# Earlier posts, claims named on ScalarE, and V gathers from place 46 in a decoder block on eight cores

### Which function is being tuned?

```python
def _peer_chunk(xc, w_peer_q, sub_keys_1, sub_keys_2, expert_u, expert_v):
    ...
    v1, i1 = lax.top_k(s1, TOPK)
    v2, i2 = lax.top_k(s2, TOPK)
    cand = (v1[..., :, None] + v2[..., None, :]).reshape(C, PEER_HEADS, TOPK * TOPK)
    cidx = (i1[..., :, None] * N_KEYS + i2[..., None, :]).reshape(C, PEER_HEADS, TOPK * TOPK)
    best, pos = lax.top_k(cand, TOPK)
    eidx = jnp.take_along_axis(cidx, pos, axis=-1).reshape(C, PEER_HEADS * TOPK)
    g = jax.nn.softmax(best, axis=-1).reshape(C, PEER_HEADS * TOPK)
    u = expert_u[eidx]
    h = jnp.einsum('cd,ced->ce', xc, u, preferred_element_type=jnp.float32)
    a = (jax.nn.gelu(h, approximate=False) * g).astype(xc.dtype)
    return jnp.einsum('ce,ced->cd', a, expert_v[eidx])
```

### What was edited?

Three things are done. The products of one-hots and slot numbers (`claims`) are made by 16 activations of 128x128 on ScalarE in place of one 128x2048 product on VectorE, in each of four units. The V tiles begin at place 46 of the gather order, and alternate with U tiles until the U tiles are all issued. On VectorE the table, the look-ups, the decision, and the first phase of posts stand earlier among the dots: the posts follow 34 dots in place of 43. On ScalarE the first GELU follows the look-ups.

```diff
--- before.py
+++ after.py
@@ -94,6 +94,7 @@
 SPAN = PICKED // PHASES
 LOTS = 4
 LOT = T // LOTS
+ALONE = 46
 ABSENT = 1 << 20
 N_EXP = NKEY * NKEY
 
@@ -114,10 +115,11 @@
 
     u = [[("u", unit, k) for k in range(TOPK)] for unit in range(UNITS)]
     v = [[("v", unit, k) for k in range(TOPK)] for unit in range(UNITS)]
-    seq = u[0] + u[1] + u[2]
-    for k in range(TOPK):
-        seq += [u[3][k], v[0][k]]
-    return seq + v[1] + v[2] + v[3]
+    all_u, all_v = sum(u, []), sum(v, [])
+    seq = all_u[:ALONE]
+    for i in range(PICKED - ALONE):
+        seq += [all_v[i], all_u[ALONE + i]]
+    return seq + all_v[PICKED - ALONE:]
 
 
 TILES = _tiles()
@@ -306,8 +308,8 @@
         gathered = [sem(f"gathered{i}") for i in range(RING)]
         w_used, u_used, v_used = sem("w_used"), sem("u_used"), sem("v_used")
 
-        first_ready, claims_ready, claimed, sums_out, table_ready = (
-            sem("first_ready"), sem("claims_ready"), sem("claimed"), sem("sums_out"), sem("table_ready"))
+        first_ready, second_ready, claims_ready, claimed, sums_out, table_ready = (
+            sem("first_ready"), sem("second_ready"), sem("claims_ready"), sem("claimed"), sem("sums_out"), sem("table_ready"))
         first_turned, first_t_ready, looked, look_cut, look_read = (
             sem("first_turned"), sem("first_t_ready"), sem("looked"), sem("look_cut"), sem("look_read"))
         expert_v_ready, owner_ready, owner_turned, hot_p_ready = (sem("expert_v_ready"), sem("owner_ready"),
@@ -942,6 +944,16 @@
                 act.wait_ge(u_used, TOPK * unit + TOPK)
                 act.activation(hid_g[:, unit, :], hid[:, unit, :], ACT.Gelu).then_inc(gelu_done, 1)
 
+            def name_claims(unit):
+
+                act.wait_ge(second_ready, unit + 1)
+                if unit:
+                    act.wait_ge(claimed, unit)
+                for k in range(TOPK):
+                    c = K_SLOT + TOPK * unit + k
+                    m = act.activation(claims[:, k, :], hot_b[unit][:, k, :], ACT.Copy, scale=con[:, c:c + 1])
+                m.then_inc(claims_ready, 1)
+
             def claims_out(unit):
 
                 act.wait_ge(claimed, unit + 1)
@@ -949,6 +961,7 @@
 
             def first_out(unit):
 
+                name_claims(unit)
                 claims_out(unit)
                 for group in range(GROUPS):
                     act.wait_ge(first_turned, GROUPS * unit + group + 1)
@@ -989,9 +1002,9 @@
             first_out(2)
             unit_exp(3)
             first_out(3)
-            unit_gelu(0)
             for n in range(UNITS * GROUPS):
                 sum_up(n)
+            unit_gelu(0)
             unit_gelu(1)
             for lot in range(LOTS):
                 spread_out(0, lot)
@@ -1275,18 +1288,12 @@
                 return dve.tensor_tensor(dst[:, :, :], con[:, K_COUNT:K_COUNT + NKEY].unsqueeze(1).to_broadcast([P, TOPK, NKEY]),
                                          half_id[:, unit, half, :].unsqueeze(2).to_broadcast([P, TOPK, NKEY]), ALU.is_equal)
 
-            def names(unit):
-
-                return con[:, K_SLOT + TOPK * unit:K_SLOT + TOPK * unit + TOPK]
-
             def claim(unit):
 
                 if unit:
                     dve.wait_ge(first_turned, GROUPS * unit)
                 one_hot(hot_a, unit, 0).then_inc(first_ready, 1)
-                link(one_hot(hot_b[unit], unit, 1))
-                dve.tensor_tensor(claims[:, :, :], hot_b[unit][:, :, :], names(unit).unsqueeze(2).to_broadcast([P, TOPK, NKEY]),
-                                  ALU.mult).then_inc(claims_ready, 1)
+                one_hot(hot_b[unit], unit, 1).then_inc(second_ready, 1)
 
             def merge(unit):
 
@@ -1386,39 +1393,42 @@
             merge(0)
             weigh(1)
             dve.wait_ge(x2_ready, 4)
-            hidden(0, 0, 8)
+            hidden(0, 0, 6)
             choose(2)
             merge(1)
             claim(2)
             weigh(2)
-            hidden(0, 8, 16)
+            hidden(0, 6, 10)
             choose(3)
             claim(3)
             merge(2)
             weigh(3)
-            hidden(1, 0, 4)
+            hidden(0, 10, 13)
             merge(3)
             make_table()
-            hidden(1, 4, 5)
+            hidden(0, 13, 14)
             for n in range(UNITS * GROUPS):
                 cut(n)
-                if n < 11:
-                    hidden(1, 5 + n, 6 + n)
-                elif n < 15:
-                    hidden(2, n - 11, n - 10)
-            hidden(2, 4, 5)
+                if n < 2:
+                    hidden(0, 14 + n, 15 + n)
+                elif n < 13:
+                    hidden(1, n - 2, n - 1)
+            hidden(1, 11, 12)
             decide()
-            hidden(2, 5, 7)
+            hidden(1, 12, 13)
             name_owners()
             hot_owners(0)
-            hidden(2, 7, 9)
+            hidden(1, 13, 14)
             hot_owners(1)
+            mask_owners(0)
+            hidden(1, 14, 16)
+            hidden(2, 0, 1)
             weigh_slots(0)
-            hidden(2, 9, 11)
-            mask_owners(0)
+            hidden(2, 1, 2)
             make_posts(0)
+            hidden(2, 2, 8)
             mask_owners(1)
-            hidden(2, 11, 16)
+            hidden(2, 8, 16)
             hidden(3, 0, 16)
             weigh_slots(1)
             make_posts(1)
```

### What does the profiler show before the change?

How to read it: one execution, slowest core, us unless ns; L and a number is a source line. 1 busy time by engine, 2 the same in 40 slices (tenths; PEclk the granted TensorE clock), 3 DMA queues, 4 the chain that set the end, 5 groups by cost and what they waited for, 6 DMA issues and landing times.

```text
span 732.2 us, 6767 instructions; the slowest of 8 cores (724.8 to 732.2 us)
## 1 busy us (share of the span) xinstructions
PE 483.2 (66%) x2776; PEld 198.5 (27%) x2776; DVE 328.5 (45%) x483; ACT 90.6 (12%) x278; POOL 188.8 (26%) x135
## 2 busy tenths in 40 slices
PE   3799998998666766597924043330585579986574
PEld 0122333333111212255613042220531124521111
DVE  0500596412000100239989999999995431000002
ACT  0000011542000010012110022430000000100000
POOL 0000000000000000005583523348488843343100
PEclk9999999999999999898965665555586789999998
DMA  9999999999999999999999999998499999999991
GB/s 259 337 339 338 344 344 333 340 342 332 340 342 336 347 342 337 334 341 343 340 329 344 338 333 330 343 337 291 162 292 345 338 341 313 343 337 340 319 326 58
DMA packets 35221, 235.57 MB, mean 322 GB/s; under 512 B 5904, under 2 KB 6160, under 8 KB 6708
## 3 DMA queue, kind: packets, MB, share of 16 engines
q0 software_dynamic: 18432, 119.05, 48.3%
q1 hardware_dynamic: 16758, 116.09, 46.8%
HBM read 249.78 MB, written 0.52 MB: 342 GB/s over the span
## 4 chain that ended last, share of the span: by engine, by line
DMA 48%; DVE 29%; PE 14%; POOL 4%; issue 3%; SPq 1%; ACT 0%; DVEq 0%; POOLq 0%
DMA ring<-weights 30%; DMA ring<-exp_v,expert_v 15%; DVE ring L1377 11%; PE sc L810 5%; DMA ring<-exp_u,expert 3%; PE z L450 3%; DVE prod L1109 2%; DVE uc L1110 2%; POOL ring L420 2%; PE z L766 2%; POOL ring L416 1%; DVE z L1311 1%; DVE hot_p L1338 1%; PE z L500 1%; DVE claims L1288 1%
## 5 line engine op out<-in xcount | busy, mean ns | idle before, releaser
L416 POOL DMA_INDIRECT ring<-exp_u,expert x64 | 101.9, 1591 | 296.2 <-DVE expert L1264 210.3
L810 PE MATMUL sc<-ring,spread 128*64 128x512 f32 x512 | 132.2, 655 | 48.8 <-DMA ring<-exp_v,expert_v 47.9
L1377 DVE SCALAR_TENSOR_TENSOR ring<-ring,x 128x2048 f32<-128x2048 f32 x64 | 144.5, 2289 | 26.9 <-DMA ring<-exp_u,expert 26.6
L420 POOL DMA_INDIRECT ring<-exp_v,expert_v x64 | 85.4, 1334 | 82.6 <-PE sc L810 56.3
L450 PE MATMUL z<-ring,xT 128*64 128x512 f32 x384 | 90.3, 601 | 20.3 <-DMA ring<-weights 20.3
L810 PEld LDWEIGHTS sc<-ring,spread 128*64 128x64 f32 x512 | 35.4, 145 | 140.9 <-DMA ring<-exp_v,expert_v 86.9
L706 PE MATMUL sc<-claims,hot_a 128*128 128x128 f32 x128 | 21.6, 347 | 52.2 <-issue 48.1
L1187 DVE BATCH_NORM_STATS2 bank_stat<-sc 128x6 f32<-128x512 f32 x2 | 1.4, 699 | 117.8 <-PE sc L810 117.7
L450 PEld LDWEIGHTS z<-ring,xT 128*64 128x64 f32 x384 | 24.8, 136 | 72.0 <-issue 37.0
L450 PE MATMUL z<-ring,mT 128*64 128x512 f32 x128 | 31.0, 604 | 16.9 <-DMA ring<-weights 16.2
L731 PE MATMUL z<-table,hot_at 128*128 128x128 bf16 x128 | 16.3, 310 | 31.3 <-ACT z L963 25.4
(11 more groups left out here) (251 smaller groups left out, 481.6 us busy)
## 6 DMA issues: line engine op xcount, KB each, us to landing
ring<-weights SPq DMA_DIRECT2D x108, 1024.0 KB, 33.2
xT<-x_t SPq DMA_DIRECT2D x1, 1152.0 KB, 11.7
ring<-exp_u,expert POOLq DMA_INDIRECT x64, 21.3
ring<-exp_v,expert_v POOLq DMA_INDIRECT x64, 29.9
out<-y SPq DMA_DIRECT2D x2, 256.0 KB, 2.1
xT<-x_t SPq DMA_DIRECT2D x1, 384.0 KB, 3.4
par<-params SPq DMA_DIRECT2D x1, 272.0 KB, 13.5
con<-consts SPq DMA_DIRECT2D x1, 172.0 KB
```

The source lines that it names most:

```text
L416: pool.indirect_dma_start(ring[n % RING][:, :], None, exp_u, bass.IndirectOffsetOnAxis(ap=expert[:, unit, k:k + 1], axis=0)).then_inc(gath ...
L420: pool.indirect_dma_start(ring[n % RING][:, :], None, exp_v, bass.IndirectOffsetOnAxis(ap=expert_v[:, TOPK * unit + k:TOPK * unit + k + 1] ...
L810: m = pe.matmul(sc[T * e:T * e + T, b, :], spread[:, unit, k, :], w[:, c:c + B], start=False, stop=last)
L1377: dve.scalar_tensor_tensor(out=row, in0=row, scalar=1.0, in1=x2[:].rearrange("p c f -> p (c f)"), op0=ALU.mult, op1=ALU.mult, accum_out=hi ...
```

### What were the times without the change?

| what | before |
|---|---|
| span of the profiled execution, slowest core | 732.2 us |
| spans of the eight cores | 724.8 to 732.2 us |
| TensorE busy | 483.2 us (66%) |
| VectorE busy | 328.5 us (45%) |
| ScalarE busy | 90.6 us (12%) |
| GpSimd busy | 188.8 us (26%) |
| moved by DMA | 235.57 MB, mean 322 GB/s |
| DMA share of the chain that ended last | 48% |
| DVE share of that chain | 29% |

### Did it help?

Change in run time: +0.37%.

The changed kernel took 735.18 us (median of 17 executions, 731.51 to 737.72) against 732.15 us for the kernel before (17 executions, 729.74 to 733.86): a ratio of 1.0037, 95% interval 1.0023 to 1.0051. In a second session both were measured again, 732.08 us (12 executions) against 731.42 us (25), ratio 1.0014, interval 1.0003 to 1.0025. The change makes the kernel a little slower, by 0.7 to 3 us.

What follows compares the result with a forecast made beforehand. The prediction took transfers to bound the kernel, except in one hole of DMA caused by VectorE. The 2 us VectorE saves, less late gathers, gave a gain of 1.5 to 2 us: 730.3 us, range 725.5 to 735.0.

Steps and rivals of the forecast that it cites:

- slots are handed out by dots: Ring for gathers: each VectorE dot takes 2.2 us and frees one slot; without one GpSimd waits, 9.27 us for a dot.
- early posts only move it: Hole of DMA at 500 to 530 us: earlier posts make it three dry stretches, together about 10 to 11 us against 12.5.
- The times on VectorE: Counted forward from dot 6: decision about 468 us (before 491), posts 499 (before 521), 44 dots done at 523 (before 525).
- the two waits that were put at 2 us each: VectorE waiting for ScalarE's claims: merge(3) should wait 2 us, the last cuts, without dots between them, 2 more.
- The three dry stretches: The hole of DMA becomes three stretches near 485, 500 and 515 us, together about 10 to 11 us against 12.5.
- 23 us between dots 37 and 43: VectorE in the kernel before: hot_p (twice 4.4 us), masks and posts were said to put 23 us between these dots.
- the same bytes are moved in the end. Everything behind, to the last V gather, moves along: Gathers from place 46: V gathers are smaller than U gathers, but total bytes stay the same and everything behind shifts along.
- gain of 1.5 to 2 us: Whole kernel: the 2 us that VectorE saves in the busy stretch, less late gathers.
- late gathers: Deduction from the 2 us that VectorE saves in the busy stretch, leaving a gain of 1.5 to 2 us.
- its 2 us: What VectorE was said to save in the busy stretch, the gain before late gathers are taken off.
- ScalarE's 16 activations: Each unit's claims on ScalarE: activations near 0.26 us, some 4 us in all, so each claim is ready 1 to 4 us later.
- The other side: Slower case, 736 us: claims cost ScalarE 6 us and the ring runs dry three times with restarts; chance of slower 0.24.

### Why was the prediction wrong?

The prediction was 730.3 us, 1.7 us faster than before, with 725.5 to 735.0 us as its range. Measured were 735.18 us, just above the range, against 732.15 us in the first session, and 732.08 us against 731.42 us in the second: slower by 0.37% and by 0.14%.

**The main cause.** The kernel is slower because the new order of VectorE's work gives back most of what ScalarE's claims bring, and the V tiles from place 46 cost the rest. With the claims alone moved to ScalarE the kernel took 727.32 us, 4.1 us less than before. With the new order of the dots, the look-ups and the posts added it took 730.65 us, 3.3 us more again; with the V tiles from place 46 as well, 732.08 us, another 1.4 us. What costs them is two waits of VectorE in the stretch in which it has no time to lose, together 3.9 us more than with the claims alone. One is at the last merge (which takes up the sums of the last unit's claims), 2.7 us in place of 0.6: three dots (6.6 us) stand ahead of it, and the claims need 4.8 us on ScalarE and 6.8 us on TensorE. The other is 1.8 us at the last cut (the step of VectorE in a look-up), ahead of which no dot is left. With the gathers in the old order, both waits taken away by moving dots, and the posts as early as in the change, the kernel took 726.44 us, 4.2 us less than with the waits.

**What bounds the kernel: right.** It was said that slots are handed out by dots, that VectorE's other work opens a hole in the transfers, and that early posts only move it. The hole went from 500-530 us to 480-510 us and from 12.1 us to 11.5 us (10 to 11 against 12.5 had been said, so it shrank less than forecast). Putting the posts alone back, with the gathers in the old order and the table, the look-ups and the decision as early as in the change, took the time from 730.65 to 729.75 us, which can't be told from nothing.

**The times on VectorE: right; the dry stretches: two, not three.** The decision was put at 468 us, the first posts at 499 us and the end of dot 44 of the 64 at 523 us. The traces have 467.6, 497.9 and 522.3 us as means over the cores, and 2.6 and 1.8 us for the two waits that were put at 2 us each. The three dry stretches forecast near 485, 500 and 515 us came out as two: 6.5 us of idle time from 480 to 490 us, 2.3 us from 500 to 510 us, and 0.1 us from 510 to 520 us. One reading behind the forecast was wrong without harm: the "23 us between dots 37 and 43" of the kernel before are the whole stretch with its six dots. VectorE's other work is 10 us there and another 9 us behind dot 43.

**The step that failed: "the same bytes are moved in the end. Everything behind, to the last V gather, moves along".** The total is the same, but what lies behind dot 44 does not simply move along. As many slots have been handed out at dot 44 in either order of gathers, but with V tiles from place 46 one or two more of them, by the place at which one counts, carry a V tile (0.81 MB on average) in place of a U tile (1.05 MB), and what wasn't moved while slots were scarce has to be moved later. In the traces 63.7 MB of gathers are left at the end of dot 44 in place of 63.2 MB; the 0.47 MB are 1.4 us at 327 GB/s, an estimate. From the end of dot 44 to the last matmul the kernels with V tiles from place 49 need 194.4 to 195.6 us, those from place 46 need 196.6 to 197.1 us. The gather order costs 1.4 us in the medians, and that cancels nearly all of the gain of 1.5 to 2 us that was forecast; late gathers had been put at no more than half a microsecond. The rest of the change doesn't move along whole either: counted from dot 6, the claims and the new order of VectorE's work together save 1.7 us at dot 44, about the 2 us that were forecast, but the medians show 0.8 us of it (731.42 to 730.65 us).

**A size that was off: what the claims are worth.** The forecast's own terms are 4.6 us of products less 2 + 2 us of waits, which gives 0.6 us; its 2 us come from counting VectorE's work forward to dot 44, and the two were not reconciled. Either way the waits were treated as the price of the claims. They belong to the order: with the dots left where they were, the last merge waits 0.6 us and the claims bring 4.1 us. ScalarE's 16 activations had been put at some 4 us, from activations of 0.27 us; they took 4.8 us. The other side, put at 736 us, was made of claims of 6 us on ScalarE and three restarts of the ring; there were two dry stretches, so it wasn't that either, though its time was nearer to the first session's.

**A starting point that was off.** The times of the kernel before were read from an execution of 733.95 us, which is 1.8 us over its median; the profiled execution of the changed kernel took 731.51 us, the least of 17. Dot 44 ends 2.7 us earlier in the trace of the changed kernel than in that of the kernel before, while the medians have the second kernel slower. This pair of traces has the changed kernel 2.4 us faster where the medians have it 0.7 to 3.0 us slower: an error of 3 to 5 us, more than the effect.

**What stays open.** The first session has the change 3.0 us slower, the second 0.7 us. The three parts are differences of medians of the second session, so they add up to its 0.7 us by construction; the other 2.3 us of the first session are unexplained. Of the order's 3.3 us, the stretch from dot 6 to dot 44 shows 2.4 us, and 1.1 us more stand between dot 44 and the last matmul (195.6 against 194.5 us). Putting the posts back took these away (194.4 us) without the median moving by more than its interval. Whether early posts cost that 1 us isn't settled. The kernel without the waits was not run with V tiles from place 46.

### What carries over to other kernels?

Where one engine hands out the buffers of a saturated transfer, time that it waits ahead of the last hole is lost at the end, and work taken from it is won (here 4.6 us of work taken gave 4.1 us, and 4.5 us of waits less gave 4.2 us): judge a reordering by that engine's idle time there, and put enough independent work between a hand-over to a slower engine and the point that needs its result (here five dots of 2.2 us covered 4.8 + 6.8 us, with the work already between them; three didn't). In a stretch limited by the number of buffers, let the fullest transfers go first (here two lighter tiles in it cost 1.4 us). And measure the parts of a combined change one by one: here one part was worth 0.57%, and the others hid it.

### What did the runs show of the hardware that had not been expected?

**A busy share near 1 hides a loss of rate.** From 420 to 470 us the DMA share of the changed kernel is 0.99 like before, but core 0 moves 329 GB/s; with the waits taken away core 4 moves 337 GB/s at the same share. As means over the eight cores that is 16.6 MB against 16.8 MB in 50 us, and the hole adds to it. The U gathers issued in these 50 us landed 10.6 us after their issue (median over the cores) in the changed kernel and 15.1 us without the waits, so fewer of them were under way at once. That this is what lowers the rate is not shown.

**VectorE's large one-hot operations hold up the issue of gathers.** A gather that GpSimd issues in 0.94 us at other times took 4.88 us when it began at 478.56 us, 0.4 us into a hot_p (the 128x4096 one-hot of the owners on VectorE) of 4.42 us. hot_p ended at 482.62 us and the gather at 483.44 us, 0.8 us later. It is so on all eight cores: each has one such gather, of 4.87 to 4.88 us. The 11 gathers of this execution that begin inside a reduction with a single input (`unit_top`, 1.02 us) take 0.94 us.

The Trainium skill (SBUF — State Buffer, Who interferes with whom) says that a VectorE instruction with two SBUF inputs contends with a GpSimd instruction that reads SBUF, that the port pair they share is an exclusive lock, and that the order of issue decides who blocks. The trace agrees: hot_p has both inputs in SBUF and was issued first. The same section reports a `tensor_tensor` that did not stall a DMA issued by GpSimd; hot_p is a `tensor_tensor`, and for these gathers the measured 4.88 us decides.

**ScalarE is 2.1 times slower at the product and still the better place for it.** 16 activations of 128x128 took 4.78 us against 2.29 us for the one instruction on VectorE, and the kernel gained 4.1 us. The Trainium skill (Perfetto Trace Analysis, Optimizing Scalar/DVE Operations) says that handing work to ScalarE may make sense when VectorE is saturated. The trace agrees: ScalarE was busy for 15.1 of the 50 us from 420 to 470 us before, VectorE for 49.55.
